# The end of a mixture-of-experts stage, worked by column halves

**Profiler page.** One profiled execution on the slowest core, in us unless ns is written; L12 is line 12 of the kernel. 1 busy time (PEld: TensorE's weight loads), 2 busy tenths in 40 slices (PEclk: granted clock), 3 DMA queues, 4 the chain that ended last, 5 costly groups with the idle time before them and its releaser, 6 DMA issues.

```text
span 3142.3 us, 30143 instructions
## 1 busy us (share of the span) xinstructions
PE 2768.4 (88%) x12918; PEld 1652.0 (53%) x12918; DVE 671.4 (21%) x1625; ACT 382.8 (12%) x734; POOL 97.0 (3%) x48
## 2 busy tenths in 40 slices
PE   8999999999999999999999999775667998766665
PEld 4567755677457774577747766222222666222221
DVE  2610013000140012600156502110011243110011
ACT  1300002000030001300022112000000222000000
POOL 1000000000000000000010000000000000000000
PEclk9999999999999999999999899887787999888787
DMA  8344443544424435344334054999999524999997
GB/s 299 98 160 145 156 135 110 178 145 146 161 94 161 161 118 168 99 143 154 122 119 146 20 187 166 410 421 421 421 421 405 209 86 185 385 421 421 421 421 313
DMA packets 245498, 703.23 MB, mean 224 GB/s; under 512 B 18683, under 2 KB 119545, under 8 KB 195955
## 3 DMA queue, kind: packets, MB, share of 16 engines
q1 hardware_dynamic: 244064, 699.43, 59.3%
q10 hardware_dynamic: 1299, 1.83, 0.2%
HBM read 698.33 MB, written 1.05 MB: 223 GB/s over the span
## 4 chain that ended last, share of the span: by engine, by line
issue 57%; DMA 21%; PE 15%; SPq 3%; POOL 2%; DVE 1%; ACT 0%; ACTq 0%; POOLq 0%; DVEq 0%
PE sco L697 8%; PE lin L697 7%; DMA ring<-in_moe_w_down 5%; DMA ring<-in_moe_w_up 5%; DMA arena<-in_moe_w_gate 3%; DMA ring<-in_moe_w_gate 3%; SPq L539 3%; DMA arena<-in_moe_w_down 2%; DMA arena<-in_moe_w_up 2%; POOL roots L2065 2%; PE trp L697 0%; PE trp L811 0%; ACT arena L1666 0%; DVE x L2138 0%; DVE small L2761 0%
## 5 line engine op out<-in xcount | busy, mean ns | idle before, releaser
L697 PE MATMUL lin<-ring,arena 128*128 128x512 f32 (+4 forms) x3324 | 1169.6, 585 | 35.6 <-DMA ring<-in_moe_w_down 16.0
L697 PEld LDWEIGHTS lin<-ring,arena 128*128 128x128 f32 (+1 forms) x3324 | 515.5, 174 | 609.0 <-issue 583.8
L697 PE MATMUL sco<-arena,ring 128*128 128x256 f32 (+1 forms) x2836 | 620.3, 380 | 3.9 <-DVE arena L2650 3.2
L697 PEld LDWEIGHTS sco<-arena,ring 128*128 128x128 f32 x2836 | 540.4, 191 | 93.7 <-issue 16.7
L697 PE MATMUL sco<-ring,arena 128*32 128x512 f32 (+2 forms) x1428 | 289.1, 823 | 169.2 <-DMA ring<-in_moe_w_gate 75.5
L697 PE MATMUL sco<-arena 128*32 128x512 f32 (+6 forms) x1360 | 253.1, 595 | 89.1 <-DMA arena<-in_moe_w_gate 32.1
L697 PE MATMUL lin<-arena 128*128 128x128 f32 (+8 forms) x1648 | 252.7, 404 | 25.0 <-DMA arena<-in_moe_w_down 11.6
L697 PEld LDWEIGHTS sco<-ring,arena 128*32 128x32 f32 (+1 forms) x1428 | 79.9, 153 | 343.9 <-issue 341.4
L2322 DVE TENSOR_TENSOR arena<-arena,sco 128x256 f32<-128x256 f32 x88 | 37.1, 421 | 825.7 <-ACT arena L1753 825.7
L697 PEld LDWEIGHTS sco<-arena 128*32 128x32 f32 (+4 forms) x1360 | 107.3, 164 | 195.7 <-issue 180.0
L697 PEld LDWEIGHTS lin<-arena 128*128 128x128 f32 (+4 forms) x1648 | 145.0, 166 | 102.1 <-issue 77.2
(11 more groups left out here) (255 smaller groups left out, 1096.5 us busy)
## 6 DMA issues: line engine op xcount, KB each, us to landing
ring<-in_moe_w_down SPq DMA_DIRECT2D x90, 1024.0 KB, 26.8
ring<-in_w_gate_up SPq DMA_DIRECT2D x88, 1024.0 KB, 5.1
ring<-in_moe_w_gate SPq DMA_DIRECT2D x86, 1024.0 KB, 26.7
ring<-in_moe_w_up SPq DMA_DIRECT2D x82, 1024.0 KB, 27.2
arena<-in_moe_w_up SPq DMA_DIRECT2D x46, 1024.0 KB, 26.7
ring<-in_w_down SPq DMA_DIRECT2D x44, 1024.0 KB, 4.9
arena<-in_moe_w_gate SPq DMA_DIRECT2D x42, 1024.0 KB, 27.3
arena<-in_moe_w_down SPq DMA_DIRECT2D x38, 1024.0 KB, 27.3
```

The lines of the kernel that those rows point to most:

```text
L697: return nc.tensor.matmul(o, lhsT, rhs, start=start, stop=stop)
```

**Starting point.**

- time, median of 3 runs: 3158.12 us (3152.59 to 3158.13)
- time of the profiled execution: 3144.09 us
- its span in the profile: 3142.3 us
- granted TensorE clock, mean: 0.934 of full speed
- PE busy: 2768.4 us (88%), 12918 matmuls
- DVE busy: 671.4 us (21%)
- ACT busy: 382.8 us (12%)
- DMA: 703.23 MB, mean 224 GB/s

**Task.**

```python
def layer_norm_2(x, g, b, eps=1e-5):
    xf = x.astype(jnp.float32)
    mu = jnp.mean(xf, -1, keepdims=True)
    var = jnp.mean(jnp.square(xf - mu), -1, keepdims=True)
    return ((xf - mu) * lax.rsqrt(var + eps)) * g + b

def second_block(x, ...):                      # DEPTH_2 = 2 layers
    h = x
    for layer in range(DEPTH_2):
        ...                                    # mixer, norm, cross attention, norm
        ff = hier_moe(h, ...)                  # two experts of 32 for each token
        h = layer_norm_2(DN_ALPHA * h + ff, ln3_g[layer], ln3_b[layer])
    return h

    def expert_block(args):                    # in grouped_experts, called by hier_moe
        xb, e = args
        h = jax.nn.silu(xb @ w_gate[e]) * (xb @ w_up[e])    # 1024 -> 512
        return h @ w_down[e]                                # 512 -> 1024
    ...
    y_assign = y_rows[dest] * gate.reshape(-1)[order][:, None]
    return jax.ops.segment_sum(y_assign, tok, num_segments=T)
```

**Change tried.** The second down pieces of the last round's experts are waited for and used one expert at a time, the first 512 output columns before the others. ScalarE copies each half of the columns by itself, the combining matmuls, the additions and the statistics go by halves too, and the second tile of the final normalisation and of the output is cut in two. All but that last cut is done in both layers.

```diff
-            for t in range(NT):
-                sp.wait_ge(ln_done, NT * LAYER_NORMS - NT + 1 + t)
-                sp.dma_start(out[0, t * P:(t + 1) * P, :], x[:, t, :]).then_inc(out_written, 16)
-            sp.wait_ge(out_written, 16 * NT)
+            for n, (t, lo, hi) in enumerate(((0, 0, D), (1, 0, 512), (1, 512, D))):
+                sp.wait_ge(ln_done, NT * (LAYER_NORMS - 1) + n + 1)
+                sp.dma_start(out[0, t * P:(t + 1) * P, lo:hi], x[:, t, lo:hi]).then_inc(out_written, 16)
+            sp.wait_ge(out_written, 16 * 3)
...
+                def last_outputs():
+
+                    for r in expert_rows:
+                        s = next(next_slot)
+                        pe.wait_ge(slot_full[s], full[s].next(16))
+                        wd = slot_rows(s).rearrange("p (k n) -> p k n", k=2)
+                        for n in range(2):
+                            for f in range(2):
+                                ins = mm(lin[r, n, :], pair_hT[:, 2 + f, r], wd[:, f, n * 512:(n + 1) * 512], start=False, stop=f == 1)
+                            if n == 1:
+                                ins.then_inc(slots_used, 1)
+                            elif r == expert_rows[-1]:
+                                ins.then_inc(lin_full, 1)
...
                     for half in range(2):
+                        if i == ROUNDS - 1 and half == 1:
+                            last_outputs()
+                            break
                         parts = expert_parts(2)
...
-                pe.wait_ge(pair_out, t_out.next())
-                combine(1)
-                pe.wait_ge(y_added, t_y.n)
-                combine(0)
-                t_y.skip(NT)
+                for n in range(2):
+                    pe.wait_ge(pair_out, t_out.next())
+                    for t in (1, 0):
+                        if n + t == 0:
+                            pe.wait_ge(y_added, t_y.n)
+                        mm(lin[:, 2 * (1 - t) + n, :], spreadT[:, t, :], pair_y[:, n * 512:(n + 1) * 512]).then_inc(combined, 1)
+                t_y.skip(2 * NT)
...
+                    if i == ROUNDS - 1:
+                        act.wait_ge(lin_full, t_lin.next())
+                        nc.scalar.activation(pair_y[:, 0:512], lin[:, 0, :], ACT.Copy).then_inc(pair_out, 1)
+                        act.wait_ge(slots_used, used.next(2 * TOGETHER))
+                        nc.scalar.activation(pair_y[:, 512:D], lin[:, 1, :], ACT.Copy).then_inc(pair_out, 1)
+                        break
...
-                add_combined()
-                dve.wait_ge(y_added, t_y.next(2))
+
+                def half_statistics(t, h):
+                    return V.bn_stats(bn[:, t, h * 6:h * 6 + 6], moe_sum[:, t, h * 512:(h + 1) * 512])
+
+                for h in range(2):
+                    for t in (1, 0):
+                        dve.wait_ge(combined, t_combined.next())
+                        dve.wait_ge(y_added, t_y.next())
+                        half = moe_sum[:, t, h * 512:(h + 1) * 512]
+                        V.tensor_tensor(half, half, lin[:, 2 * (1 - t) + h, :], ALU.add).then_inc(y_added, 1)
+                    for t in (1, 0):
+                        dve.wait_ge(y_added, t_y.n + 1 + (1 - t))
+                        ins = half_statistics(t, h)
+                t_y.skip(2)
+                ins.then_inc(dve_step, 1)
+                dve.wait_ge(dve_step, t_step.next())
...
                 for t in range(NT):
-                    for h in range(2):
-                        last = V.bn_stats(bn[:, t, h * 6:h * 6 + 6], moe_sum[:, t, h * 512:(h + 1) * 512])
-                    last.then_inc(dve_step, 1)
-                    dve.wait_ge(dve_step, t_step.next())
                     V.bn_aggr(mean_var[:, t, :], bn[:, t, :]).then_inc(dve_step, 1)
...
                 for t in range(NT):
                     dve.wait_ge(root_done, t_root.next())
-                    V.scalar_tensor_tensor(x[:, t, :], x[:, t, :], rstd[t], ring[:, s, D:2 * D], ALU.mult, ALU.add).then_inc(ln_done, 1)
+                    for lo, hi in ((0, D),) if t + 1 < NT or layer + 1 < SECOND_LAYERS else ((0, 512), (512, D)):
+                        V.scalar_tensor_tensor(x[:, t, lo:hi], x[:, t, lo:hi], rstd[t], ring[:, s, D + lo:D + hi], ALU.mult, ALU.add).then_inc(ln_done, 1)
```

More of the change, by code:

```diff
@@ L2753, in moe @@
                     dve.wait_ge(rest_added[layer], t_added.next())
+                    for t in range(NT):
+                        for h in range(2):
+                            ins = half_statistics(t, h)
+                    ins.then_inc(rest_added[layer], 1)
+                    dve.wait_ge(rest_added[layer], t_added.next())
                 if layer + 1 < SECOND_LAYERS:
```

**Outcome.** About level: a run takes 0.29% less time than it did.

The changed kernel takes 3148.57 us (median of 8 runs, 3136.58 to 3153.23), the kernel before in the same comparison 3157.49 us (8 runs, 3151.94 to 3161.19). The ratio is 0.9971 with a 95% interval of 0.9960 to 0.9983: 9.2 us less, with 5.4 to 12.6 us as the interval. That is five times the forecast 1.8 us, and outside the range.

What follows compares the result with a forecast made beforehand. The prediction took the last weights to bound the kernel at the expert stage's end. Gains of 0.6 us in each layer and 0.6 us on the last transfer made 1.8 us, giving 3156.5 us, range 3151 to 3163.

Steps and rivals of the forecast that it cites:

- forecast 1.8 us: Whole kernel: 0.6 us saved in each layer and 0.6 us on the last transfer, together 1.8 us or 0.06%.
- The last weights bound the stage: End of the expert stage: TensorE idles 5.45 us until the last down piece lands at 3119.2; first experts can fill this.
- 29 steps: Last down product: experts taken singly overlap only at the seam, taking 12.5 us and ending at 3126.4, 1.9 us later.
- The product before ended at 3124.5: Last down product of the kernel before: TensorE works from the last piece's landing at 3119.2 until 3124.5.
- The halves win about 3 us on what follows the product: Copies, combining, additions and statistics by halves win back the later product end; last normalising step ends near 3138.6, not 3139.2.
- The first layer gains 0.6 us through its last normalising step: End of the first layer's expert stage: the last normalising step ends 0.6 us earlier, as in each layer.
- The risk, a low clock because only a quarter of the columns works: Last down product: 29 steps at 0.85 us take 24.7 us, 12 more per layer, kernel about 3180 us; chance called little.

**Why the kernel became faster, and why the forecast was too small.**

**The main cause is TensorE's clock.** Before, TensorE had nothing to do for 5.5 to 6.3 us while the last down pieces were on their way. During that wait the granted clock fell from 2.4 to 1.2 GHz, and it came back only 3.0 to 4.8 us after the last piece, so that three to five of the eight steps of the product, and a part of one more, took 0.85 us a step instead of 0.43. Using the pieces one by one keeps TensorE busy through the wait; the clock stays at 1.00 and the product ends 3.6 us after the landing instead of 5.25 to 6.0. It is the clock and not the early work, since eight steps are left after the last landing in either order: with the pieces used together after the last landing, and six matmuls of no use put into the wait, the kernel took 3149.83 us (ratio 0.9977), and the way from the last landing to the end was the same 19.3 us as in the changed kernel. Without those matmuls it was 21.5 us, and the kernel took 3153.5 us (ratio 0.9986). The intervals of these two ratios overlap, so that the proof lies in the distances and in the clock of the traces and not in the times. The Trainium skill (TensorE: Matmul & The Clock Gate, section "What's actually happening") states of this gate that the throttled state is the default and that activity releases it. The 0.51 after the wait and the 1.00 without it agree. The Trainium skill (TensorE: Matmul & The Clock Gate, section "HAM oscillation — how this bites in real kernels") describes waits for DMA that make the work behind each of them start at the low clock. That is what the kernel before did at this place in both layers.

**The sum.** With nothing changed but the last pieces used one expert at a time, the way from the last landing to the end of the program goes from 23.9 us to 21.4, 2.5 us less, and the halves and the output in three parts take it to 19.3, 2.1 us less. In the first layer, from its last landing to the first transposes of the next layer, the same step gives 2.5 us (24.6 to 22.1) and the halves 0.1. Together that is 7.2 us of the 9.2 measured, and 5.0 of the 7.2 are the clock. The 23.9 and 24.6 us come from two kernels that each left one layer unchanged; by the profiled run of the kernel before itself (23.0 and 23.7 us) the sum is 5.4 us, at the lower end of the interval (5.4 to 12.6). Where the other 2 to 4 us lie is open; they are within the uncertainty of the measured 9.2.

Point by point:

- *The last weights bound the stage, the pieces land 2.5 us apart, and the first experts can fill the wait.* Right: TensorE's idle time before the last piece is gone from the trace. But what filling it gains is the clock, which the forecast did not name as a gain.
- *An expert taken singly overlaps the next only at its last step, so 29 steps, 12.5 us, and an end 1.9 us later than before.* This is the step that failed, in size and in sign: the product ended 1.6 to 2.4 us sooner than before. The second expert's first matmul started beside the fifth of the first expert's eight (3124.81 against 3123.09), so the 32 instructions need 20 steps, and a new expert can start every 1.7 us, faster than the pieces land. TensorE then waits for nothing but the last piece and ends eight steps after it. With the experts taken in turn only after the last landing the product took 10.9 us to its second copy, with the low clock in it, where 29 steps would have taken about 15. With the last pieces used one expert at a time and all else as before, the kernel took 3148.27 us (ratio 0.9981), where this step by itself would have made it slower. With eight steps of 0.43 us after the landing in place of the 29, the product would have ended at 3122.7 and not at the 3126.4 of the forecast. By this estimate the same sum would give 3.7 us more in each layer, 9.2 us in all. That it would meet the measured figure is partly luck, as the halves were put 2.4 us too high in the first layer.
- *The product before ended at 3124.5, 5.2 us after the landing.* Read rightly, but that profiled run was a mild case. In two other profiles, of kernels that left one of the two stages as it was, the product of that stage took 5.84 and 6.00 us, since the low clock lasted longer (4.4 and 4.8 us after the landing, against 3.2). A stage whose clock falls in a wait needs more than one run as a measure of its length.
- *The halves win about 3 us on what follows the product.* Oversized: 2.1 us, from 21.4 to 19.3. The normalising came 1.7 us sooner after the product, not 2.5, and the smaller last transfer gave 0.4 us, not 0.6. The statistics end sooner, but GpSimd still computes the two roots one after the other, 4.11 us for both, and VectorE waits 0.21 us for the second before it can finish the last tile.
- *The first layer gains 0.6 us through its last normalising step.* The mechanism was wrong. What follows there is 64 matmuls on TensorE itself, which wait for the combining and the additions that empty its banks, and not for the normalised rows, and so the product's 2.5 us arrive whole and the halves' gain is 0.1 us.
- *The risk, a low clock because only a quarter of the columns works.* It did not come: PEclk is 1.00 through the experts taken one at a time. The clock mattered on the other side: the low clock stood in the forecast only as this risk, and the steps of 0.85 us that the kernel before already paid after its wait were never named as something that the change wins back.

**What to carry to other kernels.**

Look at the granted clock just behind each wait of TensorE for a transfer: where it is at half, the work after the wait costs double (0.85 us a step here against 0.43), and filling the wait, with real work in another order or even with matmuls of no use, ended the product 1.6 to 2.4 us sooner here without one byte arriving earlier. An order that looks worse by its steps costs nothing as long as it runs inside the wait and keeps ahead of the landings; what comes after the last landing is what counts, and the same order put behind the landing cost 7 us a layer, of which about 5 were the order and 2 the low clock. Compare from an event inside the stage when single runs spread by more than the effect.

**What the runs showed of the hardware.**

- Matmuls on different groups of 32 output columns overlap although the instructions of one group stand in a row: the next group's first matmul started four steps (1.7 us) after this group's first, when three of its eight had not yet started. The Trainium skill (TensorE: Matmul & The Clock Gate, Part 3, section "The mechanism") describes matmuls on different tiles of the array as running concurrently, with starts about 4 ns apart. In the kernel with the extra matmuls the two rows of the first step that takes four experts together start 0.01 us apart, those of the later steps 0.03 to 0.04.
- The clock stayed at 1.00 over the 5.58 us in which the experts went one after another, with one or two groups of 32 columns at work at a time.
- The low clock behind the wait lasted 3.2 and 3.0 us after the landing in the two layers of the profiled run of the kernel before, after idle times of 5.45 and 5.53 us. In the two profiles that left one layer as it was it lasted 4.4 and 4.8 us, after 6.3 us.
